# Sliding-window attention: the mask moves from TensorE to one VectorE pass into SBUF, and the sample steps are spaced out

## The chip, the cores and the metric

One NeuronCore of a Trainium2 chip runs the whole program. The metric is the device time of one execution in microseconds (us), as the median of several runs.

## What is computed

A trunk of two layers for two request groups that share their weights: 1,024 prompt tokens and 8 x 4 sample tokens, 1,056 columns in all. Layer 0 mixes tokens by retention, layer 1 by sliding-window attention with learned sinks; each is followed by a squared-ReLU MLP. The change touches the attention of layer 1 alone:

```
def sink_softmax(s, mask, sinks):
    s = jnp.where(mask, s, NEG_INF)
    sk = sinks.astype(jnp.float32)[:, :, None, None]
    m = jnp.maximum(jnp.max(s, axis=-1, keepdims=True), sk)
    p = jnp.exp(s - m)
    return p / (jnp.sum(p, axis=-1, keepdims=True) + jnp.exp(sk - m))
```

In the prompt group (`swa_prompt`) a block of 128 queries sees its own 128 keys and the 128 before them, masked to a window of 128; there are 8 blocks, 16 query heads and 4 key heads. In the sample group (`swa_sample`) each of 8 requests has 4 new queries over 128 cached keys and its new ones.

## The kernel before

Every engine has its own instruction stream, written out by hand, and semaphores join them. Products of weights and tokens run as three passes of split fp32 operands (L1693, L1947). The time outside the attention is these products, with TensorE without gaps.

The attention works in 32 **units** (`UNITS`): two groups of heads (`p`), 8 blocks (`c`), two halves of the heads (`half`). A unit is 4 heads x 128 queries x 256 keys. Its steps, by engine:

- **S(u)**, TensorE, `scores` (L2132 on): waits for the exponentials of unit u-2, which free the two PSUM banks. It writes the mask into the banks by multiplying an identity with `mask_r` (L2142, and L2145 once more where c is 0), then adds queries times keys (L2152).
- **M(u)**, VectorE, `maxima` (L1555): copies four sinks over column 0 of the scores in PSUM (L1561), then takes the negated maximum of four times 256 columns in one instruction (L1563).
- **E(u)**, ScalarE, `exponentials` (L915): four exponentials from PSUM into one of three buffers of `e_a` in SBUF (L923), each with its sum.
- **D(u)**, VectorE, `denominators` (L1566): four reciprocals (L1569).
- **N(u)**, GpSimd, `unit_probs` (L626): a small memset (L631), then the probabilities in `e_a` times the reciprocals in place (L632). It needs D(u).
- **T(u)**, TensorE, `turn_probs` (L2158 on): eight transposes into PSUM banks 4 and 5 (L2163), four where c is 0. It needs N(u).
- **K(u)**, VectorE, `keep_turned` (L1571): copies both banks to `pt_a` (L1577).
- **V(b)**, TensorE, `block_values` (L2168 on): for the two units of block b, probabilities times values (L2179). It needs K of both. Then **H(b)** on ScalarE (`keep_out`, L930) and **L(b)** on VectorE (`keep_out_lo`, L1582) split the result.

What sets the order is the loop over u in each engine's `attention`. In pass u TensorE runs V (odd u), T(u-1), S(u+2), then a sample step; VectorE runs M(u+1), D(u), K(u-1), L (odd u), then a sample step; ScalarE runs E(u), H (odd u), then a sample step; GpSimd runs N(u), and in some passes `sample_inputs` (L604) or `sample_probs` (L618).

The sample group has its steps at fixed distances from `SMP_SLOT`: caches are turned (L2103) and kept (L935), scores made (L2113), masked (L1594 to L1600), exponentials taken (L942), probabilities scaled (L622), turned (L2119, L2121), multiplied with values (L2126, L2129) and kept (L957, L1609).

Of the kernel before, what the change touches and what calls it, by code (L numbers as in the profile page):

```python
# [22 lines left out]
ALU = mybir.AluOpType  # L23
# [75 lines left out]
A_MASK, A_SEL, A_SMP = 0, 2 * P, 2 * P + 8  # L99
A_N = A_SMP + 2 * KEYS  # L100
# [4 lines left out]
SMP_SLOT = (4, 17)  # L105
# [5 lines left out]
def trunk(nc, xT, weights, tables, attn_tables, consts, ret_masks, ret_decays, attn_consts,  # L111
          state_in, cache_k, cache_v, yT, state_p, kp_out, vp_out, state_s, ks_out, vs_out):
    with ExitStack() as ctx:
# [105 lines left out]
        mask_r = at("mask_r", o_b + 2432, [P, 2 * P], F32R)  # L219
        ident_r = at("ident_r", o_b + 3456, [P, P], F32R)  # L220
# [94 lines left out]
        mask_ready = sem("mask_ready")  # L315
# [48 lines left out]
        def turned(u):  # L364

            p, k = divmod(u, HU)
            return p * (2 * HU - 2) + (k if k < 2 else 2 * k - 2)

# [208 lines left out]
        def _(pool):  # L577
# [58 lines left out]
            for u in range(UNITS):  # L636
# [8 lines left out]
                for p in range(NPAIR):  # L645
                    if u == SMP_SLOT[p] + 5:
                        sample_probs(p)
# [4 lines left out]
        def _(act):  # L652
# [262 lines left out]
            def exponentials(u):  # L915
# [72 lines left out]
            act.copy(mask_r[:, :], acst[:, A_MASK:A_MASK + 2 * P]).then_inc(mask_ready, 1)  # L988
            act.copy(ident_r[:, :], ident).then_inc(mask_ready, 1)
# [8 lines left out]
        def _(dve):  # L998
# [556 lines left out]
            def maxima(u):  # L1555
# [3 lines left out]
                sinks = cst[:, C_SINK + PH * p:C_SINK + PH * (p + 1)].rearrange("p (s r) -> p s r", s=2)  # L1559
# [848 lines left out]
```

## Time and profile before

| | us |
|---|---|
| median of 3 runs | 2844.17 (2842.93 to 2844.49) |
| the profiled execution | 2841.45 |
| its span | 2839.7 |
| TensorE busy in the span | 2783.8 (98%) |
| VectorE busy | 1533.2 (54%) |
| ScalarE busy | 802.4 (28%) |
| GpSimd busy | 147.5 (5%) |

The span is the time from the first to the last instruction on the core, and the profiled execution's own time is a little longer. Busy time is a share of the whole program, so it says little about the attention, which takes about 140 us of it. Starts are given in us from the start of the span. Engines are named PE (TensorE; PEld is its weight load), DVE (VectorE), ACT (ScalarE), POOL (GpSimd) and SP (the queue that issues DMAs).

### The profile page before, as it was taken

The page shows a single profiled execution, that of the slowest core. Times are in us where ns is not written, and L with a number is a line of the kernel's source. Part 1 is how long each engine was busy: PE and PEld are TensorE (multiplying, and loading weights), DVE is VectorE, ACT ScalarE, POOL GpSimd, SP SyncE. Part 2 cuts the span into 40 slices and gives each one's busy share as a digit, 9 for nine tenths or more (in the row PEclk, how much of TensorE's full clock was granted, in tenths as well). Part 3 has the DMA queues.
Part 4 walks back from the last instruction along what each step waited for, and adds up shares of the span by engine and source line. Part 5 has one row for each costly group of instructions (what it writes and reads, how often), then busy time and mean ns, then how long its engine had stood idle before and what let it go on. Part 6 is the DMA issues. An engine that isn't in the chain of part 4 may idle for free.

```text
span 2839.7 us, 45291 instructions
## 1 busy us (share of the span) xinstructions
PE 2783.8 (98%) x18344; PEld 2658.1 (94%) x18344; DVE 1533.2 (54%) x2136; ACT 802.4 (28%) x1462; POOL 147.5 (5%) x114
## 2 busy tenths in 40 slices
PE   8999999999999999999999999998999999999999
PEld 8889969978997999999999999985799999999999
DVE  6543453454345577445554475456557754455554
ACT  3231142123113333222332242135423322233221
POOL 0000000000000100000000021124320000000000
PEclk9999999999999999999999999999999999999999
DMA  3232142122114111111111112230011111111112
GB/s 135 75 112 62 30 149 66 46 81 96 60 39 148 38 45 49 38 52 52 55 45 41 51 49 80 68 94 16 16 45 45 49 45 44 44 59 48 44 41 91
DMA packets 91242, 173.27 MB, mean 61 GB/s; under 512 B 9936, under 2 KB 15312, under 8 KB 90448
## 3 DMA queue, kind: packets, MB, share of 16 engines
q1 hardware_dynamic: 89200, 166.10, 18.8%
q10 hardware_dynamic: 1920, 5.41, 0.8%
q8 instruction: 92, 1.51, 0.2%
q14 instruction: 30, 0.25, 0.0%
HBM read 142.54 MB, written 25.56 MB: 59 GB/s over the span
## 4 chain that ended last, share of the span: by engine, by line
PE 93%; DVE 4%; ACT 1%; issue 1%; POOL 0%; ACTq 0%; DMA 0%; SPq 0%; DVEq 0%
PE ps L1693 61%; PE ps L1947 20%; PE ps L1829 2%; PE ps L1733 1%; PE ps L2152 1%; DVE wlo L1003 1%; PE ps L2179 1%; PE ps L1837 1%; PE ps L1817 1%; PE ps L2163 1%; ACT e_a L923 1%; PE ps L1867 1%; PE ps L1838 1%; PE ps L1839 1%; PE ps L1802 0%
## 5 line engine op out<-in xcount | busy, mean ns | idle before, releaser
L1041 DVE TENSOR_TENSOR x<-ps,x 128x1056 f32<-128x1056 f32 x168 | 211.0, 1256 | 512.9 <-PE ps L1693 512.8
L1693 PE MATMUL ps<-ahi,whi 128*128 128x352 f32 x1920 | 415.2, 324 | 3.7 <-DVE alo L1352 2.7
L1693 PE MATMUL ps<-hhi,whi 128*128 128x352 f32 x1824 | 400.9, 328 | 15.4 <-DVE hlo L1011 9.8
L1693 PE MATMUL ps<-alo,whi 128*128 128x352 f32 x1920 | 415.5, 324 | 0.0
L1693 PE MATMUL ps<-ahi,wlo 128*128 128x352 f32 x1920 | 412.0, 323 | 0.0
L1693 PE MATMUL ps<-hlo,whi 128*128 128x352 f32 x1824 | 396.4, 325 | 0.0
L1693 PE MATMUL ps<-hhi,wlo 128*128 128x352 f32 x1824 | 392.8, 324 | 0.0
L774 ACT CAST whi<-wraw 128x512 fp32r<-128x512 f32 x252 | 156.1, 619 | 628.7 <-PE ps L1693 440.1
L1693 PEld LDWEIGHTS ps<-ahi,whi 128*128 128x128 f32 x1920 | 325.3, 188 | 6.5 <-DVE alo L1352 3.3
L1693 PEld LDWEIGHTS ps<-ahi,wlo 128*128 128x128 f32 x1920 | 328.0, 189 | 0.0
L1693 PEld LDWEIGHTS ps<-alo,whi 128*128 128x128 f32 x1920 | 326.6, 187 | 0.0
L1693 PEld LDWEIGHTS ps<-hhi,whi 128*128 128x128 f32 x1824 | 309.4, 190 | 16.2 <-DVE hlo L1011 9.8
L1693 PEld LDWEIGHTS ps<-hlo,whi 128*128 128x128 f32 x1824 | 312.5, 189 | 1.9 <-issue 1.9
L1693 PEld LDWEIGHTS ps<-hhi,wlo 128*128 128x128 f32 x1824 | 312.6, 189 | 0.0
L1003 DVE TENSOR_TENSOR wlo<-wraw,whi 128x512 fp32r<-128x512 f32 x200 | 168.9, 860 | 203.4 <-ACT whi L659 202.9
L659 ACT CAST whi<-wraw 128x512 fp32r<-128x512 f32 x200 | 122.3, 617 | 412.9 <-PE ps L1693 404.3
L1272 DVE TENSOR_TENSOR wlo<-wraw,whi 128x512 fp32r<-128x512 f32 x252 | 178.9, 710 | 56.2 <-ACT whi L774 56.2
L1947 PE MATMUL ps<-hhi,wlo 128*128 128x264 f32 x896 | 183.2, 286 | 0.0
L1947 PE MATMUL ps<-hlo,whi 128*128 128x264 f32 x896 | 182.6, 285 | 0.0
L1947 PE MATMUL ps<-hhi,whi 128*128 128x264 f32 x896 | 181.9, 284 | 0.0
L1947 PEld LDWEIGHTS ps<-hhi,whi 128*128 128x128 f32 x896 | 140.7, 189 | 0.0
L1947 PEld LDWEIGHTS ps<-hhi,wlo 128*128 128x128 f32 x896 | 139.3, 188 | 0.0
(224 smaller groups left out, 3411.1 us busy)
## 6 DMA issues: line engine op xcount, KB each, us to landing
wraw<-in_weights SPq DMA_DIRECT2D x424, 256.0 KB, 2.6
s<-in_state_in SPq DMA_DIRECT2D x32, 512.0 KB, 4.1
out_state_s<-s SPq DMA_DIRECT2D x32, 512.0 KB, 4.5
zr<-z_a ACTq DMA_DIRECT2D x40, 132.0 KB, 2.4
x<-in_xT SPq DMA_DIRECT2D x8, 528.0 KB, 8.3
rope_tab<-in_tables SPq DMA_DIRECT2D x4, 1056.0 KB, 5.4
out_yT<-x SPq DMA_DIRECT2D x8, 528.0 KB, 2.7
out_state_p<-s_ret SPq DMA_DIRECT2D x4, 512.0 KB, 5.3
```

Of the source, the lines that this page charges most:

```text
L659: act.copy(whi[:, i % RING, :], wraw[:, i % RING, :]).then_inc(w_hi, 1)
L774: act.copy(whi[:, e % RING, :], part_source(e)).then_inc(w_hi, 1)
L923: act.activation(e_a[:, u % 3, j, :], scores[:, j // 2, j % 2, :], ACT.Exp, bias=ast[:, st + j:st + j + 1], accum_out=ast[:, st + 4 + j:st ...
L1003: dve.tensor_tensor(wlo[:, i % RING, :], wraw[:, i % RING, :], f32(whi[:, i % RING, :]), ALU.subtract).then_inc(w_lo, 1)
L1041: dve.tensor_tensor(blocks(x[:, k, :]), bank_set(m), blocks(x[:, k, :]), ALU.add).then_inc(mt_free, 1)
L1272: dve.tensor_tensor(wlo[:, e % RING, :], part_source(e), f32(whi[:, e % RING, :]), ALU.subtract).then_inc(w_lo, 1)
L1693: mm = pe.matmul(ps[:, 3 * (m % 2) + t, 0:TB], a[:, slot, w], b[:, s * KG + k, t * TB:(t + 1) * TB], start=(first and j == 0), stop=(last ...
L1733: mm = pe.matmul(ps[:, 7, 2 * c:2 * c + 2], squares[:, t:t + P], select, start=True, stop=True)
L1817: mm = pe.transpose(ps[:, 4, e * P:(e + 1) * P], o_tok[:, e * P:(e + 1) * P], ident)
L1829: pe.matmul(ps[:, bank, :], qk[:, j, tok], s_ret[:, j, :], start=(j == 0), stop=False)
L1837: pe.matmul(ps[:, j, :], k_hi[:, c % 2, feats], v_hi[:, c, :], start=True, stop=False)
L1947: mm = pe.matmul(ps[:, 2 * pair + t, 0:QT], a[:, e % RING, w], b[:, k, t * QT:(t + 1) * QT], start=(not adds and k == 0 and b is hi and a ...
```

## The change

- S(u) no longer writes the mask; the products start the banks. It waits for M(u-2) in place of the exponentials, since M is now the last reader of the banks. It stands behind the turning of new values and keys in passes 0 to 2.
- M(u) waits for T(u-3), which frees its buffer of `e_a`, and copies four negated sinks from `ast` to `e_a` (SBUF to SBUF; before, to PSUM). Then, for each of four heads, one `tensor_tensor_reduce` adds 255 columns of scores in PSUM and of the mask in `acst` (127 columns where c is 0), negates them, writes them to `e_a` and takes the minimum, starting from the sink. Each is built as two instructions, the pass and the read of its accumulator.
- E(u) reads `e_a` in place, with scale -1 (129 columns where c is 0).
- K(u) is shared: ScalarE copies the left half (`keep_turned_left`), VectorE the right one.
- Before M(0) VectorE negates the sinks once (16 columns).
- The sample steps lie further apart: a step that keeps a result is one pass behind the step that makes it, and the whole chain of a group takes 13 passes in place of 9. `SMP_SLOT` goes from (4, 17) to (3, 17).
- `mask_r` and `ident_r` and the two copies that filled them are gone.

```
-SMP_SLOT = (4, 17)
+SMP_SLOT = (3, 17)
...
+        def first_key(u):
+            return P - 1 if unit(u)[1] == 0 else 0
...
-                    if u == SMP_SLOT[p] + 5:
+                    if u == SMP_SLOT[p] + 7:
                         sample_probs(p)
...
                 act.wait_ge(m_ready, u + 1)
-                if u >= 3:
-                    act.wait_ge(pt_done, turned(u - 2))
-                scores = unit_scores(u)
                 for j in range(GR):
-                    act.activation(e_a[:, u % 3, j, :], scores[:, j // 2, j % 2, :], ACT.Exp,
-                                   bias=ast[:, st + j:st + j + 1], accum_out=ast[:, st + 4 + j:st + 5 + j]
-                                   ).then_inc(p_done, 1)
+                    part = e_a[:, u % 3, j, first_key(u):]
+                    act.activation(part, part, ACT.Exp, bias=ast[:, st + j:st + j + 1], scale=-1.0,
+                                   accum_out=ast[:, st + 4 + j:st + 5 + j]).then_inc(p_done, 1)
+
+            def keep_turned_left(u):
+                if unit(u)[1]:
+                    if u >= 3:
+                        act.wait_ge(pv_done, (u - 3) // 2 + 1)
+                    act.wait_ge(pt_done, turned(u) + 1)
+                    act.copy(pt_a[:, u % 3, 0, :], ps[:, 4, :]).then_inc(pt_kept, 1)
...
+                    if 1 <= u <= UNITS:
+                        keep_turned_left(u - 1)
...
-                        if slot in (0, 1):
-                            keep_cache(p, slot)
-                        elif slot == 4:
+                        if slot in (1, 3):
+                            keep_cache(p, slot // 2)
+                        elif slot == 6:
                             sample_exponentials(p)
-                        elif slot == 7:
+                        elif slot == 10:
                             keep_sample_probs(p)
-                        elif slot == 9:
+                        elif slot == 12:
                             keep_sample_out(p)
...
                 dve.wait_ge(s_done, u + 1)
-                dve.tensor_copy(unit_scores(u)[:, :, :, 0], sinks[:, :, 2 * half:2 * half + 2]).then_inc(sink_set, 1)
-                dve.wait_ge(sink_set, u + 1)
-                dve.tensor_reduce(ast[:, st:st + 4].rearrange("p (s r) -> p s r", s=2), unit_scores(u), AX.X, ALU.max,
-                                  negate=True).then_inc(m_ready, 1)
+                if u >= 3:
+                    dve.wait_ge(pt_done, turned(u - 2))
+                dve.tensor_copy(e_a[:, u % 3, :, k0].rearrange("p (s r) -> p s r", s=2),
+                                sinks[:, :, 2 * half:2 * half + 2]).then_inc(sink_set, 1)
+                for j in range(GR):
+                    s, r = divmod(j, 2)
+                    ins = dve.tensor_tensor_reduce(e_a[:, u % 3, j, lo:], unit_scores(u)[:, s, r, lo:],
+                                                   acst[:, A_MASK + lo:A_MASK + 2 * P], -1.0,
+                                                   sinks[:, s, 2 * half + r:2 * half + r + 1], ALU.add, ALU.min,
+                                                   ast[:, st + j:st + j + 1])
+                ins.then_inc(m_ready, 1)
...
-                for i, t in enumerate((0, 1) if unit(u)[1] else (1,)):
-                    dve.wait_ge(pt_done, turned(u) + i + 1)
-                    dve.tensor_copy(pt_a[:, u % 3, t, :], ps[:, 4 + t, :]).then_inc(pt_kept, 1)
+                dve.wait_ge(pt_done, turned(u + 1))
+                dve.tensor_copy(pt_a[:, u % 3, 1, :], ps[:, 5, :]).then_inc(pt_kept, 1)
...
                 if u >= 2:
-                    pe.wait_ge(p_done, GR * (u - 1))
+                    pe.wait_ge(m_ready, u - 1)
...
-                for s in range(2):
-                    pe.matmul(bank[:, s, :, :], ident_r[:, :], mask_r[:, :].unsqueeze(1).to_broadcast([P, 2, 2 * P]),
-                              start=True, stop=False)
```

In VectorE's loop a unit reads as follows before the change (a whole pass with an odd u and the start of the next; `ps` is PSUM, `pt_a` and `hlo` are in SBUF):

```order
L1561 COPY ps<-cst 128x4
L1563 TENSOR_REDUCE ast<-ps 128x4
L1569 RECIPROCAL ast<-ast 128x4
L1577 COPY pt_a<-ps 128x512 x2
L1582 TENSOR_TENSOR hlo<-ps,hhi 128x4x128
```

and with the change (the two ISA rows are the pass and the read of its accumulator, and stand four times over, once for each head):

```order
L1572 COPY e_a<-ast 128x4
L1576 ISA e_a,ast<-ps,acst,ast 128x255
L1576 ISA ast 128x1
...
L1585 RECIPROCAL ast<-ast 128x4
L1592 COPY pt_a<-ps 128x512
L1597 TENSOR_TENSOR hlo<-ps,hhi 128x4x128
```

The one reduction has become eight instructions, the small copy now has both its ends in SBUF, and one of the two large copies is gone.

TensorE's loop has this piece before the change, from V(0) on (`k_a,q_a` are the products of S, `cst,e_a` the transposes of T, `pt_a,v_a` the products of V, `cst,kc` a sample step that turns half of the caches):

```order
L2179 MATMUL ps<-pt_a,v_a 64x256 x4
L2163 MATMUL ps<-cst,e_a 128x128 x8
L2142 MATMUL ps<-mask_r,ident_r 128x512 x2
L2152 MATMUL ps<-k_a,q_a 128x256 x4
L2163 MATMUL ps<-cst,e_a 128x128 x8
L2142 MATMUL ps<-mask_r,ident_r 128x512 x2
L2152 MATMUL ps<-k_a,q_a 128x256 x4
L2103 MATMUL ps<-cst,kc 128x128 x4
L2179 MATMUL ps<-pt_a,v_a 64x256 x8
```

and with the change:

```order
L2191 MATMUL ps<-pt_a,v_a 64x256 x4
L2175 MATMUL ps<-cst,e_a 128x128 x8
L2164 MATMUL ps<-k_a,q_a 128x256 x4
L2121 MATMUL ps<-cst,kc 128x128 x4
L2175 MATMUL ps<-cst,e_a 128x128 x8
L2164 MATMUL ps<-k_a,q_a 128x256 x4
L2191 MATMUL ps<-pt_a,v_a 64x256 x8
```

The two products with the mask are gone from each S, and the first sample step stands one pass earlier, with a pass free of sample steps behind it.

## Rows read from the trace of the kernel before

**Rows 1.** Windows view, the attention: length, busy us by engine, clock, DMA share.

```profile
1889.20:2027.30 138.10, 121.82 (x890) 81.61 (x889) 96.09 (x185) 74.91 (x294) 62.63 (x75) 0.98 0.11 33
```

**Rows 2.** Timeline of one block: start us, us, engine, line, operation.

```profile
2017.07 1.95 PE L2179 MATMUL ps<-pt_a,v_a 128*64 128x256 f32 x16
...
2018.82 1.89 POOL L632 TENSOR_TENSOR e_a<-e_a,ast 128x1020 f32<-128x1020 f32 x1
2018.95 1.09 PE L2163 MATMUL ps<-cst,e_a 128*128 128x128 f32 x8
...
2019.71 1.29 DVE L1577 COPY pt_a<-ps 128x512 f32<-128x512 f32 x2 [1.01 <-PE ps L2163]
...
2020.92 0.68 DVE L1582 TENSOR_TENSOR hlo<-ps,hhi 128x512 fp32r<-128x512 f32 x1
...
2021.62 0.17 DVE L1561 COPY ps<-cst 128x4 f32<-128x4 f32 x1
2021.82 1.22 DVE L1563 TENSOR_REDUCE ast<-ps 128x4 f32<-128x1024 f32 x1
2022.96 0.17 DVE L1569 RECIPROCAL ast<-ast 128x4 f32<-128x4 f32 x1
2023.05 1.26 DVE L1577 COPY pt_a<-ps 128x512 f32<-128x512 f32 x2
...
2023.25 1.89 POOL L632 TENSOR_TENSOR e_a<-e_a,ast 128x1020 f32<-128x1020 f32 x1
...
2024.36 1.95 PE L2179 MATMUL ps<-pt_a,v_a 128*64 128x256 f32 x16 [1.76 <-DVE pt_a L1577]
```

**Rows 3.** Waits of the attention: who for whom, us, times, longest.

```profile
PE ps L2142 <- ACT e_a L923: 9.9, 7, 2.1
```

**Rows 4.** Groups of the attention by form: busy us, mean ns, idle before.

```profile
L2142 PE MATMUL ps<-mask_r,ident_r 128*128 128x512 f32 x64 | 23.9, 448 | 10.0 <-ACT e_a L923 9.9
...
L632 POOL TENSOR_TENSOR e_a<-e_a,ast 128x512 f32<-128x512 f32 x4 | 4.2, 1041 | 0.1
L2129 PE MATMUL ps<-pts,vc 128*128 128x32 f32 x32 | 3.9, 277 | 0.0
...
L622 POOL TENSOR_TENSOR sa<-sa,ast 128x318 f32<-128x318 f32 x2 | 1.4, 717 | 0.0
L1598 DVE TENSOR_TENSOR sa<-ps,acst 128x318 f32<-128x318 f32 x2 | 1.0, 488 | 0.1
```

**Rows 5.** Timeline: a normalisation on GpSimd, VectorE's operations beside it.

```profile
2012.57 1.89 POOL L632 TENSOR_TENSOR e_a<-e_a,ast 128x1020 f32<-128x1020 f32 x1
2013.55 0.68 DVE L1582 TENSOR_TENSOR hlo<-ps,hhi 128x512 fp32r<-128x512 f32 x1
2014.18 0.17 DVE L1561 COPY ps<-cst 128x4 f32<-128x4 f32 x1
```

**Rows 6.** Source view of line L1021: ns shortest, median, longest.

```profile
L1021 DVE COPY wide<-inv x14: 759/760/1140, 35.0 to 2137.5; 128x1152 f32<-128x1152 f32 x14
```

**Rows 7.** Timeline before the attention: the longest copy, and GpSimd.

```profile
1765.47 2.81 POOL L601 TENSOR_TENSOR zr<-zr,atab 128x1056 f32<-128x1056 f32 x1 [17.32 <-DMA zr<-z_a]
...
1767.76 1.14 DVE L1021 COPY wide<-inv 128x1152 f32<-128x1152 f32 x1
```

**Rows 8.** VectorE's groups by form over the whole span.

```profile
L1111 DVE SCALAR_TENSOR_TENSOR k_lo<-ps,hc,k_hi 128x256 fp32r<-128x256 f32 x32 | 15.2, 476 | 0.0
...
L1087 DVE TENSOR_TENSOR sc_t<-ps,hmask 128x128 f32<-128x128 f32 x32 | 9.0, 282 | 0.0
...
L1201 DVE COPY k<-qk 128x128 f32<-128x128 f32 x8 | 1.4, 218 | 0.0
```

**Rows 9.** Timeline of GpSimd near the start of the attention.

```profile
1901.74 0.40 POOL L608 COPY kc<-k_a 128x256 f32<-128x256 f32 x1
1902.19 0.64 POOL L613 COPY q_bd<-q_a 64x128 f32<-64x128 f32 x2
...
1903.15 1.89 POOL L632 TENSOR_TENSOR e_a<-e_a,ast 128x1020 f32<-128x1020 f32 x1
```

More of the change, by code:

```diff
@@ L99 @@
 A_MASK, A_SEL, A_SMP = 0, 2 * P, 2 * P + 8
+A_SINK = 72
 A_N = A_SMP + 2 * KEYS
@@ L218, in trunk @@
         nk = at("nk", o_b + 384, [P, NPAIR, 2, P], F32)
-        mask_r = at("mask_r", o_b + 2432, [P, 2 * P], F32R)
-        ident_r = at("ident_r", o_b + 3456, [P, P], F32R)
         kc = at("kc", o_b + 3968, [P, NB, KEYS], F32)
@@ L314, in trunk @@
         zs_done = sem("zs_done")
-        mask_ready = sem("mask_ready")
         kt_copied = sem("kt_copied")
@@ L987, in _ @@
             act.wait_ge(ac_in, 16)
-            act.copy(mask_r[:, :], acst[:, A_MASK:A_MASK + 2 * P]).then_inc(mask_ready, 1)
-            act.copy(ident_r[:, :], ident).then_inc(mask_ready, 1)
             for p in range(NPAIR):
@@ L1558, in maxima @@
                 st = 16 * (u % 4)
-                sinks = cst[:, C_SINK + PH * p:C_SINK + PH * (p + 1)].rearrange("p (s r) -> p s r", s=2)
+                k0 = first_key(u)
+                lo = k0 + 1
+                sinks = ast[:, A_SINK + PH * p:A_SINK + PH * (p + 1)].rearrange("p (s r) -> p s r", s=2)
                 dve.wait_ge(s_done, u + 1)
-                dve.tensor_copy(unit_scores(u)[:, :, :, 0], sinks[:, :, 2 * half:2 * half + 2]).then_inc(sink_set, 1)
-                dve.wait_ge(sink_set, u + 1)
-                dve.tensor_reduce(ast[:, st:st + 4].rearrange("p (s r) -> p s r", s=2), unit_scores(u), AX.X, ALU.max,
-                                  negate=True).then_inc(m_ready, 1)
+                if u >= 3:
[9 more added lines that the diff above has]
+                ins.then_inc(m_ready, 1)
             def denominators(u):
@@ L1636, in pair @@
                     if m == 5 and p:
+                        dve.tensor_scalar(ast[:, A_SINK:A_SINK + NPAIR * PH], cst[:, C_SINK:C_SINK + NPAIR * PH], -1.0,
+                                          None, ALU.mult).then_inc(sink_set, 1)
+                        dve.wait_ge(sink_set, 1)
                         maxima(0)
@@ L1661, in attention @@
                         slot = u - SMP_SLOT[p]
-                        if slot == 3:
+                        if slot == 5:
                             sample_scores(p)
-                        elif slot == 5:
+                        elif slot == 7:
                             sample_denominators(p)
-                        elif slot == 9:
+                        elif slot == 13:
                             keep_sample_out_lo(p)
@@ L2140, in scores @@
                 bank = unit_scores(u)
-                for s in range(2):
-                    pe.matmul(bank[:, s, :, :], ident_r[:, :], mask_r[:, :].unsqueeze(1).to_broadcast([P, 2, 2 * P]),
-                              start=True, stop=False)
-                    if c == 0:
-                        pe.matmul(bank[:, s, :, 0:P], ident_r[:, :],
-                                  mask_r[:, 0:1].unsqueeze(1).to_broadcast([P, 2, P]), start=False, stop=False)
                 lo = P if c == 0 else 0
@@ L2152, in scores @@
                         mm = pe.matmul(bank[:, s, r, lo:], q_a[rows, p, 2 * half + r, c * P:(c + 1) * P],
-                                       k_a[rows, p, keys], start=False, stop=(r == 1))
+                                       k_a[rows, p, keys], start=True, stop=True)
                 mm.then_inc(s_done, 1)
@@ L2194, in attention @@
             def attention():
-                pe.wait_ge(mask_ready, 2)
                 scores(0)
@@ L2202, in attention @@
                         turn_probs(u - 1)
-                    if u + 2 < UNITS:
-                        scores(u + 2)
                     if u == 0:
@@ L2214, in attention @@
                         turn_news(1, 7)
+                    if u + 2 < UNITS:
+                        scores(u + 2)
                     for p in range(NPAIR):
                         slot = u - SMP_SLOT[p]
-                        if slot in (0, 1):
-                            turn_cache(p, slot)
-                        elif slot == 3:
+                        if slot in (0, 2):
+                            turn_cache(p, slot // 2)
+                        elif slot == 4:
                             sample_scores(p)
-                        elif slot == 7:
+                        elif slot == 9:
                             sample_turn(p)
-                        elif slot == 9:
+                        elif slot == 11:
                             sample_out(p)
@@ L2236, in attention_out @@
                 pe.wait_ge(w_lo, OUT_PART + 1)
-                pe.wait_ge(p_done, GR * UNITS)
+                pe.wait_ge(m_ready, UNITS)
                 pe.wait_ge(o_lo, CH)
```

## The prediction

> **What bounds the kernel now.** I read the page first: TensorE is busy 98% of the span, and outside the attention it has no gaps that the change could fill or open. So only the attention counts. The windows view gives it 138.1 us, in which TensorE is busy 121.8, VectorE 96.1, ScalarE 74.9 and GpSimd 62.6 [rows 1]. TensorE idles 16.3 us, and no engine is full: what bounds is a chain through several of them.
>
> The timeline of one block shows that chain. V starts at 2017.07, T at 2018.95, and VectorE then works without a gap: two copies K from 2019.71, L, the small copy of the sinks, the maximum, the reciprocals D, two copies K, and the next V starts at 2024.36 when they are done [rows 2]. The block takes 7.29 us, and TensorE stands still 1.76 us at its end. Two things are to be seen. The mask products of TensorE are not on this chain. And GpSimd's product N (2018.82 to 2020.71) runs beside K and L, up to the next small copy, and costs nothing.
>
> Blocks with a sample step take longer. The wait view gives one large cause: the mask products wait 9.9 us, in 7 waits of up to 2.1, for exponentials [rows 3], because ScalarE sits in front of a sample step that TensorE has not reached.
>
> **What each edit costs or gives.**
>
> *The mask products.* Up to 23.9 us of work leaves TensorE [rows 4]. That gives time only where the chain passes through it. In the block above it does not, so I count nothing for it. Of TensorE's 121.8 us some 98 to 104 stay (rows of matmuls overlap), 3.1 to 3.2 us for each of 32 units.
>
> *M(u), by the pass.* No row shows this instruction. The nearest one takes 256 columns from PSUM, a second tensor from SBUF and a scalar per partition in 0.476 us [rows 8]. An instruction of VectorE starts up to 0.08 us before the one in front has ended by its row: D is 0.17 long and the copy behind it starts 0.09 later [rows 2]. That makes a pass 0.395 us. The read of the accumulator is a tiny instruction, so I take the 0.09 from D to the next start. M(u) is the small copy, 0.1, and four times 0.48: **2.0 us**, where the small copy and the maximum took 1.34 (2021.62 to 2022.96). Low end: the plain form of 128 columns takes 0.282 and 512 columns take 0.68 [rows 5, 8], so 255 cost 0.41, less 0.08, and the read nothing: M is 1.4. High end: nothing overlaps, 0.476 and 0.17: M is 2.7. I take 2.0, since the row nearest in form gives it.
>
> The Trainium skill has another price: its page "Vector Engine (DVE) Microarchitecture Reference", section 5.2, measured about 75 ns per instruction over a column rate of 1.04 ns, which would be an estimate of 0.42 for pass and read and 1.8 for M.
>
> *The small copy.* It is the point of this change that I think decides. Today it writes to PSUM and takes 0.17 us while N runs from 2012.57 to 2014.46, and the operation with one operand in PSUM and one in SBUF keeps its 0.68 too [rows 5]. With the change it reads and writes SBUF. A copy within SBUF is another thing: 1,152 columns take 0.76 us and 128 columns 0.218 [rows 6, 8], which is faster than a column per cycle of the other rows, and the one such copy that met a GpSimd operation took 1.14. That one began at 1767.76 and ended at 1768.90; GpSimd's operation ended at 1768.28, and the copy ended 0.62 us after that, which is its own time at full rate [rows 7]. So it stood still until GpSimd was done. The passes have one tensor in PSUM, as L1582, and I count no such wait for them.
>
> The Trainium skill has the rule in "SBUF — State Buffer", section "SBUF: two separate sides": VectorE and GpSimd share a pair of SBUF ports, and an operation holds it for its whole length against copies that use both ports. By that rule a copy of four columns waits as a long one does; the trace agrees for 1,152 columns.
>
> Now follow the order. M(u+1) stands in front of D(u) on VectorE, and N(u) needs D(u). N(u-1) is running when the small copy of M(u+1) comes up, as in rows 2 and 5. So N(u-1), M(u+1), D(u), N(u), M(u+2) stand one behind the other, where today N runs beside M. From the end of N to D is 2.0 (M). From D to the end of N is 2.18: D at 2022.96, N from 2023.25 for 1.89 [rows 2]. **A unit takes 4.18 us, a block 8.4**, where a free block took 7.29. K(u-1) and L (1.3 together) lie under N. TensorE's 3.2 per unit lie under the 4.18, and so do ScalarE's 2.9 (74.9 over 32 units [rows 1], and the copy that it takes over, which took VectorE 0.6).
>
> *K's second copy to ScalarE.* On the new chain it is hidden. Only at the last step, D(30) to V(14), 1.4 us in rows 2, is one copy of 0.63 less in front: -0.6.
>
> *Sample steps.* Spacing them takes away the waits of rows 3, but these were part of the old chain; on the new one TensorE has 1.0 us to spare per unit anyway. What they add to the new chain is what GpSimd and VectorE do in it: two scalings of 0.72 and a memset, 1.6 [rows 4]; the inputs of the second group, 1901.74 to 1902.83, 1.1 [rows 9]; VectorE's masking behind a copy that is within SBUF too, 0.17, 0.49 for the mask and as much for the maximum of the same columns, twice, 2.4 [rows 4]; and TensorE's products of cached values, nearly 2 us each time [rows 4], with a smaller product in front, of which the slack leaves about 0.5, twice, 1.0. Together 6.1. SP's loads of the second group's caches wait for the first group's scores and outputs. The scores stand in the same pass as before (7), the outputs one later (14), and what is loaded behind them is first used in pass 28.
>
> *The start.* S(2) now stands behind the turned values, as S(2) waited before for exponentials; both orders bring M(2) at about the same time. GpSimd's set-up steps in front of N(2) [rows 9] can hold up M(3): 0 to 1.4 us, I take +0.7. Negating the sinks costs 0.2 before M(0), and S(0) and S(1) come sooner by their masks; the two copies that filled the mask's tiles stood far ahead, beside products.
>
> **The sum.** Before, N(2) starts at 1903.15 [rows 9] and D(30) at 2022.96 [rows 2]: 119.8 us. After: N(2) 1.89; 27 steps of 4.18 from N(2)'s end to N(29)'s, 112.9; less for units 16 and 17, whose N takes 1.04 and not 1.89 [rows 2, 4] and whose passes have 128 columns less, 0.13 each, together -2.8; M(31) 2.0; sample steps 6.1. That is 120.1, or +0.3. With -0.6 and +0.7: **+0.4 us**. The profiled execution's own time is 2841.45, and would be 2841.9; the median of the runs shown, 2844.17, is 2.7 above it, so I predict **2844.6**: TensorE gets lighter, and the chain through VectorE and GpSimd takes the place of the old one at about the same length. A measurement of this kernel can tell about 0.2%, 5.7 us, from no change.
>
> **Rivals.**
>
> *The pass is dearer (slower).* Place: the 29 times that M stands on the new chain. Each 0.01 us on pass and read adds 29 x 4 x 0.01 = 1.16 us. From 0.53 per pair on, the loss passes 5.7 us; at the high end, 0.646, it is +19: 2864. For it: two instructions with a state between them may not overlap at all, and no row shows one. Against: every short row of VectorE overlaps. 0.30; its middle is near 2854.
>
> *The pass is cheaper.* By the low end, 0.33, M is 1.4 and the sum falls by 17; by 0.42 it falls by 7, to 2837. The page named above speaks for the second. 0.08.
>
> *The small copy does not wait (faster).* Four columns may not need what 1,152 do; only the long copy met GpSimd. Then N lies beside M again. A block is V 1.88, T 1.1, K 0.6, L 0.6 and 0.15 for its wait on ScalarE, M 2.0, D 0.1, K 0.7: 7.1 against 7.29, or -2.9 over 15 blocks; the waits of rows 3 go, -9.9; some sample work now fits in TensorE's slack, about -1. Together -14: 2830. 0.17. This rival is also the one in which the spacing and the lighter TensorE do what they can.
>
> **How the numbers follow.** Forecast 0.45; dearer pass 0.30; cheaper 0.08; no wait 0.17. Faster by over 0.2% holds the last two, 0.25; within 0.2% the forecast, 0.45; slower 0.30. The range takes in the cheaper pass, part of the case without the wait, and the dearer pass up to about 0.6 per pair: 2832 to 2859.
>
> **What would show it.** The small copy's group should have a mean far above 0.17 us, up to 1.5, and its ends should fall on the ends of N. N's starts should lie 4.2 us apart, in step with M. The passes should last 0.47 or so and start, with their reads, 0.48 apart. TensorE should wait in nearly every unit, for N. The mask's rows are gone, and the attention is as long as before. If the small copy takes 0.17 while N runs, the forecast is wrong and blocks of 7.1 should be there. If N's starts lie 4.5 or more apart, the rows of the passes will say why.

## The result, and the profile after

| | before | after |
|---|---|---|
| median, us (lowest to highest of 6 runs each) | 2843.89 (2840.96 to 2845.18) | 2829.06 (2826.39 to 2833.45) |
| the profiled execution, us | 2841.45 | 2826.39 |
| VectorE busy in the span, us | 1533.2 | 1549.7 |

The ratio of the times is 0.9951, with a 95% interval of 0.9938 to 0.9963. The change makes the kernel 14.8 us faster. The forecast was 2844.6 and its range began at 2832, so the result lies outside it.

Busy times of the whole span, from the page of the kernel after:

```profile
PE 2763.8 (98%) x18272; PEld 2644.6 (94%) x18272; DVE 1549.7 (55%) x2333; ACT 819.8 (29%) x1488; POOL 147.5 (5%) x114
```

Windows view of its attention, with the columns of [rows 1]:

```profile
1885.80:2012.00 126.20, 105.63 (x824) 72.22 (x822) 113.30 (x383) 90.47 (x320) 61.37 (x75) 0.97 0.12 37
```

The attention is 12 us shorter, and TensorE does 16 us less in it. That alone explains nothing: TensorE still idles 20.6 us of it, where it idled 16.3 before. It was not what bounded the free blocks (those without a sample step), and it is not now. VectorE is busy 113.3 of 126.2 us, but part of that is waiting, as its groups by form show:

```profile
L1576 DVE CUSTOM_DVE_ANT_0 e_a<-ps,acst,ast 128x255 f32<-128x255 f32 x112 | 47.2, 475 | 0.0
...
L1572 DVE COPY e_a<-ast 128x4 f32<-128x4 f32 x32 | 25.9, 808 | 1.5 <-PE ps L2164 1.4
...
L1576 DVE DVE_READ_ACCUMULATOR2_ANT ast<- 128x1 f32 x128 | 10.2, 80 | 0.0
...
L1585 DVE RECIPROCAL ast<-ast 128x4 f32<-128x4 f32 x32 | 5.4, 170 | 1.7 <-ACT e_a L923 1.7
```

32 copies of four columns take 25.9 us. The source view of the line has their shortest, median and longest, in ns:

```profile
L1572 DVE COPY e_a<-ast x32: 161/790/1727, 1887.3 to 2006.5; 128x4 f32<-128x4 f32 x32
```

The timeline of one unit says why. Columns are start, duration, engine, line and operation:

```profile
1999.06 0.17 DVE L1585 RECIPROCAL ast<-ast 128x4 f32<-128x4 f32 x1
...
1999.35 1.89 POOL L634 TENSOR_TENSOR e_a<-e_a,ast 128x1020 f32<-128x1020 f32 x1
...
1999.77 1.49 DVE L1572 COPY e_a<-ast 128x4 f32<-128x4 f32 x1
...
2001.17 0.47 DVE L1576 CUSTOM_DVE_ANT_0 e_a<-ps,acst,ast 128x255 f32<-128x255 f32 x1
...
2001.57 0.08 DVE L1576 DVE_READ_ACCUMULATOR2_ANT ast<- 128x1 f32 x1
2001.57 0.47 DVE L1576 CUSTOM_DVE_ANT_0 e_a<-ps,acst,ast 128x255 f32<-128x255 f32 x1
...
2002.79 0.17 DVE L1585 RECIPROCAL ast<-ast 128x4 f32<-128x4 f32 x1
...
2003.07 1.89 POOL L634 TENSOR_TENSOR e_a<-e_a,ast 128x1020 f32<-128x1020 f32 x1
```

The small copy comes up at 1999.77, and ends at 2001.26, 0.02 after GpSimd's N (1999.35 + 1.89 = 2001.24). Of the 32 copies 22 end like this, within 0.06 us behind the end of an N; the one at 1930.71 ends with a scaling of the sample group (1930.68 + 0.72). Then come four passes, the reciprocals D at 2002.79 and the next N at 2003.07. This is the chain that the prediction drew: N(u-1), M(u+1), D(u), N(u), each behind the other. The Trainium skill's rule of the exclusive lock ("SBUF — State Buffer", section "SBUF: two separate sides") is that whichever of the two engines starts first holds their shared ports for its whole instruction, and the other one stands; this row agrees with it.

What the prediction did not have is the pitch. The first pass starts at 2001.17, 0.07 before N has ended by its row, and the next at 2001.57, and the read of the first one's accumulator starts at the same moment as the second pass: its 0.08 us lie beside that pass. From the first pass to D, 2001.17 to 2002.79, a pair takes **0.405 us** and not 0.48. From the end of N to D it is 1.55 us and not 2.0, and in 20 of the 29 steps from N(2) on N starts 3.72 or 3.73 us behind the last one, as GpSimd's timeline shows:

```profile
1901.59 1.89 POOL L634 TENSOR_TENSOR e_a<-e_a,ast 128x1020 f32<-128x1020 f32 x1
...
1905.32 1.89 POOL L634 TENSOR_TENSOR e_a<-e_a,ast 128x1020 f32<-128x1020 f32 x1
```

A block is then 7.45 us, which is longer than the free block of before, 7.29 [rows 2]. So the gain is not in the free blocks. It is in the blocks with sample steps: the longest distance between two starts of V was 11.15 us before and is 9.85, and the 15 of them add up to 129.5 us before and 120.7 after. The waits of [rows 3] are gone, and TensorE now waits for N, though in about every second unit and not in nearly every one (wait view of the attention; its weight loads wait 15 times):

```profile
ACT pt_a L932 <- PE ps L2175: 27.2, 22, 4.6
PEld ps L2175 <- POOL e_a L634: 18.8, 15, 2.6
PE ps L2175 <- POOL e_a L634: 13.0, 14, 2.2
```

The attention, cut at the same events in both profiled executions, in us:

| stretch | before | after | difference | predicted |
|---|---|---|---|---|
| start of the attention to N(2) | 15.0 | 12.4 | -2.6 | +0.7 |
| N(2) to D(30) | 119.8 | 110.6 | -9.2 | +0.3 |
| D(30) to the first product behind the attention | 4.1 | 3.5 | -0.6 | -0.6 |
| sum | 138.9 | 126.5 | -12.4 | +0.4 |

The other 2.7 us between the two profiled executions lie ahead of the attention, where the change only takes out two copies of ScalarE; the start of the attention lies between 1884.1 and 1890.8 in the executions of this document, so this is no more than they differ by anyway. The granted clock differs as well. In the first stretch the changed kernel's execution has the full clock, 1.00. The variant "after, sample steps not spaced" from the experiments runs the same instructions there at a mean clock of 0.87 and takes 13.2 us, not 12.4. So about 0.8 of the -2.6 is the clock. Windows view of the stretch, the changed kernel first:

```profile
1885.51:1897.87 12.36, 8.47 (x70) 6.01 (x67) 10.93 (x48) 6.21 (x28) 3.54 (x10) 1.00 0.46 130
1885.24:1898.44 13.20, 9.99 (x70) 7.09 (x67) 11.14 (x48) 6.21 (x28) 3.53 (x10) 0.87 0.45 134
```

One number of the change's description is to be set right here: the passes of units with c = 0 have 128 columns (`lo` is `first_key` + 1 = 128), and not 127.

### The profile page after: what moved, and what is told of

Same layout as the page of the kernel before. It is cut to its first block, busy times and chain, and to the rows that moved or that the text cites. A ratio compares the mean times of both kernels' runs of the same rounds, so it can differ in the third digit from the quotient of the medians.

```text
span 2824.6 us, 45397 instructions
## 1 busy us (share of the span) xinstructions
PE 2763.8 (98%) x18272; PEld 2644.6 (94%) x18272; DVE 1549.7 (55%) x2333; ACT 819.8 (29%) x1488; POOL 147.5 (5%) x114
## 4 chain that ended last, share of the span: by engine, by line
PE 91%; DVE 6%; issue 1%; ACT 1%; DMA 0%; ACTq 0%; SPq 0%; POOL 0%; DVEq 0%
PE ps L1711 61%; PE ps L1965 20%; PE ps L1847 2%; DVE e_a L1576 1%; PE ps L1751 1%; DVE wlo L1010 1%; DVE e_a L1572 1%; PE ps L1855 1%; PE ps L1835 1%; PE ps L1885 1%; PE ps L1857 1%; PE ps L1856 1%; PE ps L1820 0%; PE ps L1898 0%; DVE pt_a L1592 0%
```

## The experiments

Each row below is timed against the kernel before on the same chip, whose medians in the three groups of runs were 2843.33, 2841.81 and 2842.05; the first row is the result itself, against 2843.89. "Attention" is the sum of the table above, from the profiled execution. A variant "of after" is the changed kernel with one edit. The medians of the kernel before differ by 2.1 us between groups, so of smaller differences the attention's length says more. But it comes from one execution, and each attention has between one and four stretches with a granted clock of about 0.5, at different places. One that falls on the chain costs up to 2 us: the step from N(15) to N(16) takes 7.17 us in the changed kernel, where V(6) takes 3.31, and 5.20 in the variant with both copies K on VectorE, where V(6) takes 1.95. A difference of 2 us between two attentions is therefore no finding by itself.

| variant | median, us | ratio (95%) | attention, us |
|---|---|---|---|
| after | 2829.06 | 0.9951 (0.9938 to 0.9963) | 126.5 |
| after, small copy as a reduction | 2818.66 | 0.9911 (0.9897 to 0.9925) | 116.2 |
| after, one more pass per unit | 2836.63 | 0.9974 (0.9963 to 0.9985) | 134.5 |
| reduction and one more pass | 2820.27 | 0.9922 (0.9910 to 0.9934) | 118.7 |
| before, one small copy more | 2843.04 | 1.0007 (0.9998 to 1.0015) | 141.6 |
| before, sample steps spaced | 2827.92 | 0.9950 (0.9938 to 0.9962) | 129.0 |
| after, sample steps not spaced | 2834.12 | 0.9971 (0.9960 to 0.9982) | 131.0 |
| reduction, sample steps not spaced | 2826.53 | 0.9947 (0.9931 to 0.9962) | 124.5 |
| after, mask products back | 2830.87 | 0.9962 (0.9949 to 0.9975) | 129.9 |
| reduction, mask products back | 2828.02 | 0.9951 (0.9937 to 0.9965) | 123.7 |
| after, both copies K on VectorE | 2832.83 | 0.9961 (0.9949 to 0.9973) | 126.2 |
| after, S(2) to S(4) at their old places | 2827.80 | 0.9949 (0.9935 to 0.9962) | 127.6 |
| reduction, H and L ahead of K | 2814.12 | 0.9902 (0.9886 to 0.9918) | 111.9 |

**Does the small copy's wait for GpSimd set the pace?** The two copies within SBUF that VectorE makes beside GpSimd's work are written as a reduction over one element, which moves the same numbers:

```
-                dve.tensor_copy(e_a[:, u % 3, :, k0].rearrange(...), sinks[...]).then_inc(sink_set, 1)
+                dve.tensor_reduce(e_a[:, u % 3, :, k0].rearrange(...),
+                                  sinks[...].unsqueeze(3), AX.X, ALU.max).then_inc(sink_set, 1)
...
-                chain(dve.tensor_copy(sa[:, :, 0:1], ...to_broadcast([P, 2, 1])))
+                chain(dve.tensor_reduce(sa[:, :, 0:1], ...to_broadcast([P, 2, 1, 1]), AX.X, ALU.max))
```

> The changed kernel with its two small copies within SBUF (the sinks of M, the sinks of the sample step) written as a reduction over one element, which puts the same values in the same places. Theory (ports): the small copy waits for N because of its form; a reduction, like the reciprocals, does not, so its group has a mean of about 0.17 us and not 0.8, N lies beside M, and a block goes from 7.45 us to about 6.8 to 6.9. Over the free blocks and the start of the others that is 6 to 10 us less than the changed kernel: 2819 to 2823, 0.7 to 0.9% below the kernel before. Rival (order): N, M and D stand one behind the other because of what they wait for, not because of ports; then the small operation still ends where N ends and the time stays at 2829, 0.5% below.

It took 2818.66 us, 10 less than the changed kernel, and its attention is 10.3 shorter. Its timeline shows the small operation beginning while N runs, 0.15 us long, and the passes running beside N:

```profile
1908.10 1.89 POOL L634 TENSOR_TENSOR e_a<-e_a,ast 128x1020 f32<-128x1020 f32 x1
...
1908.47 0.15 DVE L1572 TENSOR_REDUCE e_a<-ast 128x4 f32<-128x4 f32 x1
1908.54 0.47 DVE L1576 CUSTOM_DVE_ANT_0 e_a<-ps,acst,ast 128x255 f32<-128x255 f32 x1
...
1910.42 0.18 DVE L1585 RECIPROCAL ast<-ast 128x4 f32<-128x4 f32 x1 [0.19 <-ACT e_a L923]
...
1910.72 1.89 POOL L634 TENSOR_TENSOR e_a<-e_a,ast 128x1020 f32<-128x1020 f32 x1
```

N's starts are no longer even: the next one comes 2.62 us later, the one behind it at 1914.92, 4.20 later, and a free block takes 6.82 us, not 7.45. So the wait is real and it is the instruction's form that causes it: the data, the places and the order of the program are the same.

**What does a pass more cost on the chain?** One more pass of 128 columns in each M, to a tile that nothing reads, with its read:

```
+                dve.tensor_tensor_reduce(scratch[...], unit_scores(u)[:, 0, 0, P:],
+                                         acst[:, A_MASK + P:A_MASK + 2 * P], -1.0,
+                                         sinks[:, 0, 2 * half:2 * half + 1], ALU.add, ALU.min, ast[...])
                 for j in range(GR):
```

> The changed kernel with one more pass of 128 columns and its read in each M, into a tile that nothing reads. The row of such a pass starts 0.27 us before the next. Theory (serial chain of N, M and D): every one of the 29 steps grows by 0.27, 3.73 to 4.00, so 7 to 8 us more than the changed kernel: about 2837. Rival (the gain is TensorE's lighter load, and VectorE has room in the chain): less than 2 us more.

The attention grew by 8.0 us. A pass and read of this size start 0.27 us apart, so 29 of them on the chain are 7.8. The median grew by 7.6. That the attention's 8.0 comes so near to 7.8 is partly luck: 2.6 of it lie ahead of N(2), in part by the clock, and 5.5 between N(2) and D(30), where the step from N(15) to N(16) came out 0.5 shorter. The even steps show the price without that: N's pitch went from 3.73 to 4.0, as its GpSimd timeline shows:

```profile
1907.72 1.89 POOL L635 TENSOR_TENSOR e_a<-e_a,ast 128x1020 f32<-128x1020 f32 x1
...
1911.72 1.89 POOL L635 TENSOR_TENSOR e_a<-e_a,ast 128x1020 f32<-128x1020 f32 x1
```

In these steps the chain passes through each M in full, and the price of a pass counts once for each unit. This is the sensitivity that the prediction stated, tested with a known weight.

**The same pass with the wait gone.** Both edits together:

> The small copies as reductions and one more pass of 128 columns in each M together. Theory: with N beside M, only one M of the two in a block lies on the chain, so the pass costs 0.27 once per block, 3 to 5 us more than the kernel with the reductions alone, against 7 to 8 in the serial chain. Rival: the same 7 to 8 us as without the reductions.

The attention grew by 2.5 us over the reduction alone, not by 8, and the free block by 0.27 (7.09 against 6.82), once for two units. The reduction's execution has a V of 3.10 us near its end where this one has 1.95, and the block with it takes 8.72 against 7.10, so at a like clock the growth is nearer to 4 than to 2.5. A dearer pass is half covered once N can run beside M.

**A small copy put into the kernel before.** This adds the suspected wait without the rest of the change; the copy goes to four columns of `ast` that nothing reads:

```
                 dve.wait_ge(s_done, u + 1)
+                dve.tensor_copy(ast[:, 80:84].rearrange("p (s r) -> p s r", s=2), sinks[...])
```

> The kernel before with one more small copy of four columns within SBUF in each M, into columns that nothing reads. Theory (ports): it waits for N wherever N is running when it comes up, so its group has a mean of 0.3 us or more, with single copies of 1 us. As M has 1.2 us and not 1.65 behind it, the serial chain would be 3.5 us per unit, below the 3.65 of a free unit before, so the time grows by 0 to 4 us. Rival (four columns never wait): 0.17 us each, and under 2 us more in all.

Source view of the added line, in ns:

```profile
L1561 DVE COPY ast<-cst x32: 157/226/1721, 1886.5 to 2020.1; 128x4 f32<-128x4 f32 x32
```

The longest wait is there again, 1.72 us, but the median is 0.23: the kernel before has K and L in front of M, and M mostly comes up when N is near its end. In its timeline the copy starts at 1933.53 and takes 0.94, to 1934.47, and N from 1932.56 takes 1.89, to 1934.45. The attention grew by 2.7 us and the median by 1.2, which its interval does not tell from nothing; the attention's execution has four stretches at half the clock, and that of the kernel before has two. The wait can be made in the old kernel, but there it is not what sets the pace: blocking costs only where it comes early in N.

**The spacing alone.** The kernel before with the sample steps placed as in the change, and nothing else:

```
-SMP_SLOT = (4, 17)
+SMP_SLOT = (3, 17)
...
-                    if u == SMP_SLOT[p] + 5:
+                    if u == SMP_SLOT[p] + 7:
...
-                        if slot in (0, 1):
-                            keep_cache(p, slot)
-                        elif slot == 4:
+                        if slot in (1, 3):
+                            keep_cache(p, slot // 2)
+                        elif slot == 6:
...
```

> The kernel before with the spaced sample steps alone. Theory: in the old chain the waits of the mask products for exponentials, 9.9 us in 7 waits, came from sample steps one pass too close; spacing takes most of them away: 6 to 10 us less than before, 2834 to 2838, ratio 0.9965 to 0.998. Rival: the waits move elsewhere in the block and the time stays within 3 us of before.

It took 2827.92 us, 13.9 less than the kernel before: within the noise as much as the whole change. The waits of the mask products that took 9.9 us in 7 times [rows 3] are down to this (wait view of its attention):

```profile
PE ps L2142 <- ACT e_a L923: 2.4, 2, 2.0
```

Its profiled execution, at 2832.7, was the longest of its six, and its attention of 129.0 holds one V at half the usual rate near the end (3.30 us from 2013.98, where others take 1.95). So the 9.9 us that its attention saves are rather too few for it.

**The rest of the change without the spacing.** The same edit the other way, in the changed kernel:

```
-SMP_SLOT = (3, 17)
+SMP_SLOT = (4, 17)
...
```

> The changed kernel with the sample steps at their old places. Theory (serial chain): a unit leaves TensorE and ScalarE about a microsecond free, so steps that stand close cost part of what they cost before: 3 to 8 us more than the changed kernel, 2832 to 2837. Rival (spacing is nearly the whole gain): 12 us or more, back to the time before.

The median is 2834.12, 7.7 below the kernel before, and the attention 4.5 longer than with the spacing. So the two parts of the change are worth 13.9 and 7.7 us alone and 14.8 together: they overlap nearly whole. The first has few waits of TensorE for exponentials left and the second has none, since S no longer waits for them; what those waits cost can be had back once.

**The spacing where the copy's wait is gone.** The reduction with the sample steps at their old places:

> The small copies as reductions, with the sample steps at their old places. Theory: spacing takes waits of ScalarE and TensorE for each other away and is worth the more the shorter the chain beside them: about 10 us in the kernel before, 4.5 in the serial chain, and here between them or above, 6 to 12 us more than with the reductions alone. Rival: M's banks are now free without the exponentials, so close steps no longer hold S back: under 4 us.

Its attention is 8.2 us longer than with the spacing, and its median 7.9. With the chain through GpSimd cut, the sample steps are again what bounds the blocks in which they stand.

**Are the mask products off the path?** Two for each unit are put back in front of S, which overwrites what they wrote; this is their work without their effect (the smaller third one, where c is 0, stays out):

```
+                for s in range(2):
+                    pe.matmul(bank[:, s, :, :], ident_r[:, :], mask_r[:, :]..., start=True, stop=True)
```

> The changed kernel with the two mask products put back in front of each S, where the products then overwrite what they wrote. Each pair takes 0.65 us of TensorE. Theory (serial chain through VectorE and GpSimd, 3.73 per unit, of which TensorE fills 3.1): TensorE comes to about 3.7 and is hidden or nearly: 0 to 5 us more than the changed kernel, below 2834. Rival (the gain is what left TensorE): 12 us or more come back, 2841.

The attention grew by 3.4 us for up to 23.9 us of work on TensorE [rows 4], the median by 1.8. Of the 3.4 us 2.6 lie ahead of N(2), where some 0.8 can be the clock, and the free blocks stay at 7.45. On the chain they are nearly hidden.

The same with the reduction:

> The small copies as reductions and the mask products back in front of each S (0.65 us per unit). Theory: with N beside M a block takes 6.8 us, and TensorE with the mask needs 1.9 for V and twice 2.6 for T, mask and S, so about 7.1 to 7.4 per block: the mask products cost 5 to 9 us here, against 3 in the serial chain. The lighter TensorE is worth that much only once the ports are free. Rival: TensorE has room here too, 0 to 3 us.

Now they cost 7.5 us of the attention (free blocks of 7.43 to 7.68 against 6.82) and 9.4 of the median. With the wait gone TensorE is close enough to the path that taking work from it pays. Moving the mask was worth something, but the small copy, which came with it, hid the gain.

**K's second copy.** Both copies on VectorE, as before the change:

```
-                    if 1 <= u <= UNITS:
-                        keep_turned_left(u - 1)
...
+                for i, t in enumerate((0, 1) if unit(u)[1] else (1,)):
+                    dve.wait_ge(pt_done, turned(u) + i + 1)
+                    dve.tensor_copy(pt_a[:, u % 3, t, :], ps[:, 4 + t, :]).then_inc(pt_kept, 1)
```

> The changed kernel with both copies of K on VectorE, as before the change. Theory (serial chain): a second copy of 0.6 us lies after D, beside N. K and L then take 1.9 us between D and the next small copy, and N with its start 2.2, so it stays hidden: 0 to 3 us more than the changed kernel. Rival (VectorE's sum of work counts): 0.6 in each of 28 units, 10 us or more.

The attention is 126.2 us against 126.5, but the two do not compare as they are: the step from N(15) to N(16) is 2.0 us shorter here, mostly by the clock. Beside that the last stretch is 0.6 longer, as predicted, and a free block takes 7.53 and not 7.45. The median is 3.8 higher, with runs from 2826.16 to 2837.06. So the copy stands nearly under N, and costs an estimated 1 to 2 us in all (0.6 and some 13 free blocks of 0.08); whether it is more the runs do not show.

**S earlier on TensorE.** S(u+2) stands right behind T(u-1), ahead of the turning of new values and keys. This moves it in passes 0 to 2 alone, as before the change; in the others nothing stood between the two:

```
+                    if u + 2 < UNITS:
+                        scores(u + 2)
                     if u == 0:
...
-                    if u + 2 < UNITS:
-                        scores(u + 2)
```

> The changed kernel with S(u+2) back in front of the turning of values and keys in passes 0 to 2. Theory: only the start can move. S(2) needs M(0), which ends before the turned values are ready to be made, so S(2) comes sooner; but the turned values and M(2) stand behind other waits, so it is 0 to 1 us either way. Rival: the place of S(2) is what made the start of the attention 2.6 us shorter than before: 2 us or more come back.

It took 2827.80 us, with an attention of 127.6. All of the 1.1 us that the attention grew lie ahead of N(2), 13.4 against 12.4, at a clock of 0.87 against 1.00; the two variants at that clock with S in its new place and the small copy kept take 13.2 and 13.3 there. So the new place of S(2) did not make the start shorter by more than 0.2. Whether M waits for scores later in the attention, this edit does not test.

**A version that is faster than both kernels.** In the kernel with the reduction, H (ScalarE) and L (VectorE) of odd passes stand ahead of the copies K, so that they take V's result while T is still running:

```
-                    if 1 <= u <= UNITS:
-                        keep_turned_left(u - 1)
                     if u >= 3 and u % 2:
                         keep_out(u // 2 - 1)
+                    if 1 <= u <= UNITS:
+                        keep_turned_left(u - 1)
```

(and the same swap in VectorE's loop, with `keep_out_lo` and `keep_turned`)

> The small copies as reductions, and in each odd pass ScalarE's H and VectorE's L in front of their copies of T's banks instead of behind. Theory: a block's chain is V, T, K, L, M, D, K, and L stands between K and M; in front of K it lies beside T, where VectorE waits. It costs ScalarE's copy 0.5 us there. A block goes from 6.82 to 6.3 to 6.5, where TensorE with 6.0 is near: 4 to 7 us less than with the reductions alone, about 2813. Rival: K comes later by as much as L is long, and nothing or a loss of 1 to 3 us comes of it.

It took 2814.12 us, ratio 0.9902 (0.9886 to 0.9918), clearly below the changed kernel. Its attention is 111.9 us, and free blocks take 6.57 to 6.87. Against the reduction alone, at 0.9911 (0.9897 to 0.9925), the intervals overlap. Of the 4.4 us between the attentions about 2 are one block, 8.72 against 6.61, whose V takes 3.10 us in the reduction's execution and 1.95 here, mostly by the clock; the rest, some 2.4 us, is spread over the other blocks. Timeline of the place, where H now begins as V ends (1916.42) and L follows it:

```profile
1914.47 1.95 PE L2192 MATMUL ps<-pt_a,v_a 128*64 128x256 f32 x16
...
1916.46 0.59 ACT L937 CAST hhi<-ps 128x512 fp32r<-128x512 f32 x1 [0.38 <-PE ps L2192]
...
1917.08 0.69 DVE L1597 TENSOR_TENSOR hlo<-ps,hhi 128x512 fp32r<-128x512 f32 x1 [0.72 <-ACT hhi L937]
1917.09 0.59 ACT L932 COPY pt_a<-ps 128x512 f32<-128x512 f32 x1
...
1917.69 0.68 DVE L1592 COPY pt_a<-ps 128x512 f32<-128x512 f32 x1
```

## Why the prediction was wrong, step by step

**The mechanism held in the main.** The small copy waits for N in 22 of 32 units, its end falls on N's, and N's starts lie in step with M. TensorE waits for N in about half of the units; the prediction had nearly every one. The signs that the prediction asked for are in the rows: the small copy's mean is 0.81 us, and its longest wait 1.73. The reduction shows it from the other side: with only the form of the copy changed, 10.3 us of the attention go.

**The term that failed is "M(u), by the pass", at 2.0 us.** It was made of 0.1 for the small copy and four times 0.48: 0.395 for a pass, and 0.09 for the read of its accumulator, from the pitch behind a reciprocal [rows 2]. Both parts were too dear. Passes with their reads start 0.405 apart, 0.01 over the prediction's pass alone: the read should not have been added to it. That is 0.30 us in a unit. The small copy should not have been added either: a blocked copy of four columns ends 0.02 to 0.06 behind N and not 0.1, and the first pass starts 0.07 before N has ended. That is the other 0.15, rounding included. The step from end of N to D is 1.55 and not 2.0, a unit 3.73 and not 4.18. Over 27 steps that is 12.2 us, about 8 by the reads and 4 by the copy, and most of the 15.5 by which the median was missed. The added pass confirms what a pass weighs: 0.27 us more made the even steps 0.27 longer. The estimate that the prediction worked out from the Trainium skill ("Vector Engine (DVE) Microarchitecture Reference", section 5.2), 0.42 for pass and read, was closer than the row that I chose, and the measured pitch is 0.015 below it.

Prices from 0.33 to 0.42 stood as a rival with a chance of 0.08, and the dearer pass had 0.30. That was the wrong way round: the cheap price needed only the overlap that the prediction itself read from every short row of VectorE, the dear one an instruction that overlaps with nothing. The measured case is this cheaper pass, and more: its sum, -7 at 0.42, is -8.7 at 0.405 (1.16 us for each 0.01). The rest of the 15.5 is the copy's 0.15 in a unit, the start, and 2.7 us ahead of the attention, less what the sample steps cost above their price.

**The start was mis-sized.** Predicted +0.7, measured -2.6. N(2) starts 12.4 us into the attention and not 15.0. GpSimd's set-up steps are done at 1897.2 and N(2) starts at 1897.87, so what the prediction feared there did not happen. About 0.8 of the miss is the clock, as shown with the result. M(0) and M(1) have passes of 128 columns, which start 0.27 apart, and S(2) no longer waits for exponentials; which of these gave the rest no run takes apart.

**The sample steps came out dearer, in part by the clock.** With the measured pitch put into the prediction's own sum (N(2) 1.89, 27 x 3.73, -2.8, and 1.55), 101.3 us come out without sample steps. Measured are 110.6, so they and what else delays the chain cost 9.3, not 6.1. Step by step it is the product term that was mis-sized: the two steps with VectorE's masking are 1.1 longer than the pitch each, 2.2 in all (the prediction's 2.4, where its rows add up to 2.3). A scaling on GpSimd costs 0.7 once, where the small copy waits for it too. The two steps behind TensorE's products of cached values are 3.4 and 1.9 longer, where the prediction had 0.5 each. In the first of them N starts at 1947.62 and next at 1954.79, and V(6) takes 3.31 us behind the products. Windows view of that V, with the granted clock behind the engines' columns:

```profile
1946.83:1950.10 3.27, 3.27 (x18) 1.59 (x17) 0.67 (x7) 0.00 (x0) 2.48 (x4) 0.56 0.49 137
```

The granted clock is 0.56 there, near the lower of the two levels. At the higher one, in the variant with both copies K on VectorE, that step takes 5.20 and not 7.17. So an estimated 1.5 to 2 of the 9.3 us are the clock.

**The spacing was given nothing on the new chain, and that was half wrong.** The prediction said that its waits were part of the old chain and that TensorE had 1.0 us to spare in a unit. Unspaced, the attention is 4.5 us longer. In the kernel before it gives 13.9 us of the median, more than the 9.9 of [rows 3] that the prediction credited to it in the rival without the wait; and in that rival the 7.9 us that it gives beside the reduction are the nearest measure.

**K's second copy and the mask products were priced nearly right**, at next to nothing: the copy -0.6 at the last step, as predicted, and 0.08 in a free block; the mask products at most 3.4 us of the attention, against 23.9 of work [rows 4].

**The rival that named 2830 was wrong.** "The small copy does not wait" gave 2830, which is the measured time to within 1 us, but its mechanism is not there: the copy waits for an N in 22 of 32 units. That the number fits is luck. The kernel in which that mechanism does hold, the reduction, takes 2818.66. Its free block is 6.82, where the rival had 7.1. A matching total is no proof of a cause.

**The whole in one account.** Against before, a free block became 0.16 us longer (the small copy's wait), the blocks with sample steps became shorter (the waits for exponentials are gone), so that N(2) to D(30) is 9.2 less, and the start and the end gained 3.2, of which about 0.8 is the clock.

## What to carry to other kernels

Price an instruction in a chain by the distance between starts of such instructions, not by the rows' durations added up, and when a term stands on a chain 29 times, keep both its ends in the range with an honest chance. Do not add a blocked instruction's own length behind the end that it waits for without a row that shows it: the copy of 1,152 columns ended 0.62 us behind it [rows 7], that of four columns 0.02. Look at each tiny copy within SBUF on VectorE beside a long GpSimd operation: four columns stood still for up to 1.7 us, and another form of the same move cost 0.15 and gave back 10 us. Where a change has several parts, time each alone: here moving the sample steps alone gave as much as the whole change, and the rest, which gave 7.7 us alone, added nothing to it until the copy's wait was taken away.

## What the runs showed of the hardware

- The read of an accumulator on VectorE has a row of 0.08 us, but 124 of the 128 in the changed kernel start together with the next instruction. Pairs of pass and read start 0.405 us apart with 255 columns and 0.27 with 128: an estimate of 1.06 ns for each column, and 0.13 us for the pair without them. How the 0.13 divides between the two the runs do not show. ScalarE's read has 0.19 us, and exponentials from SBUF start 0.49 apart.
- A copy within SBUF waited for GpSimd's operation at each of three sizes: 1,152 columns [rows 7], four columns (up to 1.73 us), and two columns. The copy of two columns in the kernel before with spaced steps ends at 1982.52, and N at 1982.50:

```profile
1980.61 1.89 POOL L632 TENSOR_TENSOR e_a<-e_a,ast 128x1020 f32<-128x1020 f32 x1
...
1981.58 0.94 DVE L1594 COPY sa<-cst 128x2 f32<-128x2 f32 x1
```

- A reduction over one element, also within SBUF, starts and ends while N runs: those of M took 0.14 to 0.16 us, beside N as elsewhere.
- V takes 1.95 us or 3.0 to 3.6, by the clock granted to TensorE. Both cases stand in like places of the program in different executions: the last V of the kernel before with spaced steps took 3.30 after a wait of 1.76 us, and the last one of the changed kernel 1.95 after a wait of 2.04. What decides between them the runs do not show.
